# Building an expert-block row table with one-hot products on TensorE in place of scatters to DRAM, in a two-layer hybrid mixture-of-experts kernel

**Profile.** One profiled execution on the slowest core, in us unless ns is written; L12 is line 12 of the kernel. 1 busy time (PEld: TensorE's weight loads), 2 busy tenths in 40 slices (PEclk: granted clock), 3 DMA queues, 4 the chain that ended last, 5 costly groups with the idle time before them and its releaser, 6 DMA issues. The chain is left out here.

```text
span 3582.0 us, 43728 instructions
## 1 busy us (share of the span) xinstructions
PE 3009.7 (84%) x15207; PEld 2295.4 (64%) x15207; DVE 2092.8 (58%) x2149; ACT 1657.4 (46%) x1764; POOL 928.3 (26%) x754
## 2 busy tenths in 40 slices
PE   7869999999979759999999941878878599999992
PEld 2269696988948527877777731434445387777781
DVE  6741323232132448988888867242234598888886
ACT  5432222222221107878888731113321388778781
POOL 0000000000000053466665610012300434666540
PEclk9979999999989689999999975888987799999996
DMA  9732021111042319999999964100012599999995
GB/s 323 251 137 71 30 60 47 54 48 53 13 145 84 117 59 357 401 373 380 389 387 382 389 278 201 50 5 0 0 53 87 191 383 362 365 369 375 354 355 229
DMA packets 193033, 735.20 MB, mean 205 GB/s; under 512 B 35030, under 2 KB 73128, under 8 KB 133416
## 3 DMA queue, kind: packets, MB, share of 16 engines
q1 hardware_dynamic: 144732, 641.42, 47.8%
q0 software_dynamic: 44032, 84.06, 6.1%
q10 hardware_dynamic: 4176, 8.39, 0.6%
HBM read 711.32 MB, written 89.52 MB: 224 GB/s over the span
## 5 line engine op out<-in xcount | busy, mean ns | idle before, releaser
L1325 DVE TENSOR_TENSOR gu_lo<-raw_gu,gu_hi 128x2048 fp32r<-128x2048 f32 x288 | 659.8, 2292 | 118.7 <-ACT gu_hi L1267 116.8
L1267 ACT ACTIVATE gu_hi<-raw_gu 128x2048 fp32r<-128x2048 f32 x288 | 551.9, 1917 | 263.4 <-DMA raw_gu<-in_exp_w_gu 263.1
L80 PE MATMUL bank<-gu_hi,xT_hi 128*128 128x512 f32 x1152 | 469.0, 407 | 6.1 <-DVE gu_lo L1325 6.1
L82 PE MATMUL bank<-gu_hi,xT_lo 128*128 128x512 f32 x1152 | 456.8, 397 | 0.0
L81 PE MATMUL bank<-gu_lo,xT_hi 128*128 128x512 f32 x1152 | 455.7, 396 | 0.0
L80 PE MATMUL bank<-w_hi,hT_hi 128*128 128x256 f32 x1536 | 438.3, 285 | 17.2 <-issue 10.1
L82 PE MATMUL bank<-w_hi,hT_lo 128*128 128x256 f32 x1536 | 434.1, 283 | 0.0
L81 PE MATMUL bank<-w_lo,hT_hi 128*128 128x256 f32 x1536 | 431.0, 281 | 0.0
L1162 POOL DMA_INDIRECT rows<-h,from_row x144 | 327.7, 2276 | 122.5 <-POOL from_row L1159 120.8
L1329 DVE TENSOR_TENSOR down_lo<-raw_down,down_hi 128x2048 fp32r<-128x2048 f32 x144 | 330.1, 2292 | 38.7 <-ACT down_hi L1271 25.5
L879 POOL MEMSET nowhere<- 128x224 uint32 (+1 forms) x2 | 0.5, 270 | 1351.2 <-POOLq L192 1351.2
(11 more groups left out here) (272 smaller groups left out, 5321.2 us busy)
## 6 DMA issues: line engine op xcount, KB each, us to landing
raw_gu<-in_exp_w_gu SPq DMA_DIRECT2D x288, 1024.0 KB, 15.3
raw_down<-in_exp_w_down SPq DMA_DIRECT2D x144, 1024.0 KB, 14.9
ring<-in_ada_w SPq DMA_DIRECT2D x24, 2048.0 KB, 9.8
picked<-y SPq DMA_DIRECT2D x20, 2048.0 KB, 15.2
w<-in_ret_w_in SPq DMA_DIRECT2D x32, 1024.0 KB, 5.8
raw_wo<-in_ret_w_o SPq DMA_DIRECT2D x8, 1024.0 KB, 5.0
raw_oT<-oT SPq DMA_DIRECT2D x4, 1536.0 KB, 7.8
h<-h SPq DMA_DIRECT2D x10, 512.0 KB, 2.6
```

What stands on the lines that cost most here:

```text
L80: pe.matmul(out, hi, w_hi, start=first, stop=False)
L82: return pe.matmul(out, lo, w_hi, start=False, stop=final)
L1267: act.activation(gu_hi[:, j, s * HK:(s + 1) * HK], raw_gu[:, j, s], ACT.Copy).then_inc(gu_hi_ready[s], 1)
L1325: dve.tensor_tensor(gu_lo[:, j, at], raw_gu[:, j, s], gu_hi[:, j, at].bitcast(F32), ALU.subtract).then_inc(gu_ready[s], 1)
```

**Timings so far.**

| what | value |
|---|---|
| median of three runs | 3577.58 us (3573.07 to 3581.44) |
| the profiled execution's own time | 3583.97 us |
| its span | 3582.0 us |
| mean granted TensorE clock | 0.919 of full |
| granted clock, 1217 to 1238 us (router logits of layer 0) | 0.50 |
| granted clock, 1268 to 1320 us / 2777 to 2800 us | 0.92 / 0.99 |
| busy: PE / DVE / ACT / POOL | 84% / 58% / 46% / 26% |
| scatters of the table: count, span of one, landing from issue (median) | 80, 0.96 us, 2.3 us (2.1 for the last three of layer 0) |
| last scatter of layer 1, start | 2807.83 us |
| last residual add of `route` in layer 1 | 2797.89 to 2799.12 us |
| first transfer of `experts` in layer 1 | 2814.28 us |

**Task.**

```python
def moe_ffn(h, router_w, router_bias, w_gu, w_down, sh_gu, sh_down):
    s = jax.nn.sigmoid((h @ router_w).astype(jnp.float32))          # 64 experts
    ...
    _, eidx = lax.top_k(jnp.where(emask, sel, -jnp.inf), TOP_K)     # 8 picks a token
    w = jnp.take_along_axis(s, eidx, axis=1)
    w = w / jnp.sum(w, axis=-1, keepdims=True) * ROUTED_SCALE
    flat = eidx.reshape(-1)
    order = jnp.argsort(flat)
    tok = order // TOP_K
    sizes = jnp.bincount(flat, length=N_EXPERTS).astype(jnp.int32)
    gu = lax.ragged_dot(h[tok], w_gu, sizes)
    g, u = jnp.split(gu, 2, axis=-1)
    y = lax.ragged_dot(jax.nn.silu(g) * u, w_down, sizes)
    y = y[jnp.argsort(order)].reshape(n, TOP_K, h.shape[-1])
    routed = jnp.einsum('nkd,nk->nd', y, w.astype(y.dtype))
    gs, us = jnp.split(h @ sh_gu, 2, axis=-1)
    return routed + (jax.nn.silu(gs) * us) @ sh_down
```

**Modification.** The numbers 0 to 127 and 0 to NB-1 and each pick's number are made as constants. For each tile and pick VectorE makes two one-hot rows per token: one for the place within a block (128 wide), one for the block (NB wide), the latter multiplied by the pick number plus one. TensorE sums their products over all tiles and picks into one PSUM region, 128 x NB, which VectorE turns into the pick number and, by a shift, the token row; an unused entry becomes a number out of bounds. The table stays in SBUF.

```diff
@@ Book
-        self.table_dram = nc.dram_tensor(f"table_{name}", [self.blocks * P, 2], U32).ap()
+        self.row_of = k.sb(ctx, "row_of", [P, 2, self.blocks], U32)
@@ route, sync
-            sp.wait_ge(made, 1)
-            sp.dma_start(book.table_dram.rearrange("(p b) o -> p (b o)", p=P), nowhere[:]).then_inc(table_zeroed, 16)
@@ route, gpsimd
+            pool.iota(slot_no_i[:], [[1, P]], base=0, channel_multiplier=0).then_inc(made, 1)
+            pool.iota(block_nos_i[:], [[1, NB]], base=0, channel_multiplier=0).then_inc(made, 1)
+            pool.iota(pick_no_i[:], [[P * TOPK, n], [1, TOPK]], base=1, channel_multiplier=TOPK).then_inc(made, 1)
...
-            pool.wait_ge(table_zeroed, 16)
-            pool.wait_ge(slots_ready, 1)
-            for t in range(n):
-                for j in range(TOPK):
-                    pool.indirect_dma_start(book.table_dram, bass.IndirectOffsetOnAxis(ap=book.slot[:, t, j:j + 1], axis=0),
-                                            entry[:, t, j], None).then_inc(scattered, 16)
-            pool.wait_ge(scattered, 16 * n * TOPK)
+            pool.tensor_copy(slot_no[:], slot_no_i[:]).then_inc(numbered, 1)
+            pool.tensor_copy(block_nos[:], block_nos_i[:]).then_inc(numbered, 1)
+            pool.tensor_copy(pick_no[:], pick_no_i[:]).then_inc(numbered, 1)
@@ route, tensor, in the loop over tiles
                 if t + GU < n:
                     gate_up(t + GU)
+                pe.wait_ge(placed, t + 1)
+                for j in range(TOPK):
+                    mm = pe.matmul(table_ps, at_place[:, t, j], at_block[:, t, j], start=(t == 0 and j == 0), stop=(t == n - 1 and j == TOPK - 1))
+                mm.then_inc(table_done, 1)
                 pe.wait_ge(prodT_ready, t + 1)
@@ route, vector (multiply(0), multiply(1) move ahead of the wait on ranks_ready)
             then(dve.tensor_scalar(book.slot[:], top_slot[:], -1.0, None, ALU.add))
-            dve.sem_inc(slots_ready, 1)
+            dve.tensor_scalar(place_i[:], book.slot[:], P - 1, None, ALU.bitwise_and).then_inc(slots_ready, 1)
+            dve.tensor_scalar(block_i[:], book.slot[:], 7, None, ALU.logical_shift_right).then_inc(slots_ready, 1)
+            dve.wait_ge(slots_ready, 2)
+            dve.tensor_copy(place[:], place_i[:]).then_inc(slots_ready, 1)
+            dve.tensor_copy(in_block[:], block_i[:]).then_inc(slots_ready, 1)
+            dve.wait_ge(slots_ready, 4)
+            dve.wait_ge(numbered, 3)
...
+            def place_picks(i):
+                for j in range(TOPK):
+                    dve.tensor_scalar(at_place[:, i, j], slot_no[:], place[:, i, j:j + 1], None, ALU.is_equal)
+                    ins = dve.tensor_scalar(at_block[:, i, j], block_nos[:], in_block[:, i, j:j + 1], pick_no[:, i, j:j + 1], ALU.is_equal, ALU.mult)
+                ins.then_inc(placed, 1)
+
             for i, t in enumerate(tiles):
+                place_picks(i)
                 for j in range(TOPK):
                     then(dve.scalar_tensor_tensor(junk[:], pos[:, i], top_slot[:, i, j:j + 1], w[:, i], ALU.is_equal, ALU.mult,
                                                   accum_out=book.weight[:, i, j:j + 1]))
...
                 dve.tensor_tensor(x_sb[:, t], x_sb[:, t], gated[:, i % 2], ALU.add).then_inc(x_ready, 1)
+                if i == n - 1:
+                    dve.wait_ge(table_done, n)
+                    then(dve.tensor_scalar(unused[:], table_ps, 0.0, float(NOWHERE), ALU.is_equal, ALU.mult))
+                    then(dve.scalar_tensor_tensor(book.row_of[:, 1], table_ps, -1.0, unused[:], ALU.add, ALU.add))
+                    then(dve.tensor_scalar(book.row_of[:, 0], book.row_of[:, 1], 3, None, ALU.logical_shift_right))
@@ experts
-            sp.dma_start(table, book.table_dram.rearrange("(b p) o -> b p o", p=P)).then_inc(table_in, 16)
...
-            pe.wait_ge(table_f_ready, 1)
-            for way in range(2):
-                mm = pe.transpose(small_ps[:, way * book.blocks:(way + 1) * book.blocks], table_f[:, way],
-                                  ident[0:book.blocks, 0:book.blocks])
-            mm.then_inc(table_turned, 1)
...
-            dve.wait_ge(table_in, 16)
-            dve.tensor_copy(table_f.rearrange("b o p -> b p o"), table).then_inc(table_f_ready, 1)
-            dve.wait_ge(table_turned, 1)
-            dve.tensor_copy(row_of[:].rearrange("p o b -> p (o b)"), small_ps[:, 0:2 * book.blocks]).then_inc(row_of_ready, 1)
```

More of the change, by code:

```diff
@@ L819, in route @@
         block_no_i = k.sb(ctx, "block_no_i", [P, 1], I32)
-        entry = k.sb(ctx, "entry", [P, n, TOPK, 2], U32)
-        nowhere = k.sb(ctx, "nowhere", [P, NB * 2], U32)
+        slot_no_i, block_nos_i = k.sb(ctx, "slot_no_i", [P, P], I32), k.sb(ctx, "block_nos_i", [P, NB], I32)
+        pick_no_i = k.sb(ctx, "pick_no_i", [P, n, TOPK], I32)
+        slot_no, block_nos = k.sb(ctx, "slot_no", [P, P]), k.sb(ctx, "block_nos", [P, NB])
+        pick_no = k.sb(ctx, "pick_no", [P, n, TOPK])
+        place_i, block_i = k.sb(ctx, "place_i", [P, n, TOPK], U32), k.sb(ctx, "block_i", [P, n, TOPK], U32)
+        place, in_block = k.sb(ctx, "place", [P, n, TOPK]), k.sb(ctx, "in_block", [P, n, TOPK])
+        at_place = k.sb(ctx, "at_place", [P, n, TOPK, P])
+        at_block = k.sb(ctx, "at_block", [P, n, TOPK, NB])
+        unused = k.sb(ctx, "unused", [P, NB])
         s = k.sb(ctx, "s", [P, n, E])
@@ L851, in route @@
         ranks = bank[:, 1, 0:n * E].rearrange("p (t e) -> p t e", t=n)
+        table_ps = bank[:, 1, n * E:n * E + NB]
         gu_ps = [bank[:, 2 + g] for g in range(GU)]
@@ L857, in route @@
             k.sem(x) for x in ("gu_done", "silu_ready", "prod_ready", "prod_turned", "prodT_ready", "y_done", "gated_ready", "x_ready"))
-        table_zeroed, scattered, expert_out = k.sem("table_zeroed"), k.sem("scattered"), k.sem("expert_out")
+        numbered, placed, table_done, expert_out = k.sem("numbered"), k.sem("placed"), k.sem("table_done"), k.sem("expert_out")
         made, logits_ready, s_ready, mask_ready, ranks_ready, slots_ready = (
@@ L878, in _ @@
         def _(pool):
-            pool.memset(nowhere[:], NOWHERE).then_inc(made, 1)
             pool.memset(ones_bf[:], 1.0).then_inc(made, 1)
@@ L882, in _ @@
             pool.iota(block_no_i[:], [[0, 1]], base=0, channel_multiplier=1).then_inc(made, 1)
-            pool.iota(entry[:, :, :, 0], [[P, n], [0, TOPK]], base=0, channel_multiplier=1).then_inc(made, 1)
-            pool.iota(entry[:, :, :, 1], [[P * TOPK, n], [1, TOPK]], base=0, channel_multiplier=TOPK).then_inc(made, 1)
-            pool.wait_ge(made, 2)
+            pool.iota(slot_no_i[:], [[1, P]], base=0, channel_multiplier=0).then_inc(made, 1)
+            pool.iota(block_nos_i[:], [[1, NB]], base=0, channel_multiplier=0).then_inc(made, 1)
+            pool.iota(pick_no_i[:], [[P * TOPK, n], [1, TOPK]], base=1, channel_multiplier=TOPK).then_inc(made, 1)
+            pool.wait_ge(made, 6)
             pool.affine_select(out=before[:], in_=ones_bf[:], compare_op=ALU.is_gt, fill=0.0, base=0,
                                pattern=[[1, P]], channel_multiplier=-1).then_inc(made, 1)
-            pool.wait_ge(made, 7)
-            pool.wait_ge(table_zeroed, 16)
-            pool.wait_ge(slots_ready, 1)
-            for t in range(n):
-                for j in range(TOPK):
-                    pool.indirect_dma_start(book.table_dram, bass.IndirectOffsetOnAxis(ap=book.slot[:, t, j:j + 1], axis=0),
-                                            entry[:, t, j], None).then_inc(scattered, 16)
-            pool.wait_ge(scattered, 16 * n * TOPK)
+            pool.tensor_copy(slot_no[:], slot_no_i[:]).then_inc(numbered, 1)
+            pool.tensor_copy(block_nos[:], block_nos_i[:]).then_inc(numbered, 1)
+            pool.tensor_copy(pick_no[:], pick_no_i[:]).then_inc(numbered, 1)
         @block.tensor
@@ L1005, in _, with multiply @@
             then(dve.tensor_copy(block_no[:], block_no_i[:]))
+            def multiply(t):
+                dve.wait_ge(silu_ready, t + 1)
+                if t >= 2:
+                    dve.wait_ge(prod_turned, t - 1)
+                dve.tensor_tensor(prod[:, t % 2], act_g[:, t % GU], gu_ps[t % GU][:, FF:2 * FF], ALU.mult).then_inc(prod_ready, 1)
+            multiply(0)
+            multiply(1)
             dve.wait_ge(ranks_ready, 1)
@@ L1032, in _ @@
             then(dve.tensor_copy(book.last_pair[:, 1:2], pairs_f[:]))
[L1034 to L1041, removed]
-            dve.wait_ge(gate_in, 16 * len(streams))
+            dve.wait_ge(gate_in, 16 * len(streams))
+            def place_picks(i):
[3 more added lines that the diff above has]
+                ins.then_inc(placed, 1)
             for i, t in enumerate(tiles):
+                place_picks(i)
                 for j in range(TOPK):
@@ L1076, in experts @@
         y = k.sb(ctx, "y", [P, 2, D])
-        table = y[0:book.blocks, 0, 0:2 * P].bitcast(U32).rearrange("b (p o) -> b p o", o=2)
```

(5 more changed lines are left out.)

**After the run.** The kernel now needs 0.93% more time.

| | before | after |
|---|---|---|
| median | 3580.75 us (5 runs) | 3612.95 us (5 runs) |
| ratio | | 1.0093, 95% interval 1.0072 to 1.0114 |
| profiled execution, own time / span | 3583.97 / 3582.0 us | 3611.32 / 3609.6 us |
| VectorE's first routing operation to its last, layer 0 / 1 | 72.3 / 51.8 us | 106.2 / 79.0 us |
| from there to the first transfer of `experts`, layer 0 / 1 | 17.3 / 15.2 us | 1.3 / 1.1 us |

The kernel became slower by 32 us in the medians and by 27.6 us in the two profiled spans. `gated` is VectorE's product of a tile's result with its gate, `xT_lo` the first thing that VectorE makes of the gathered token rows in `experts`.

A forecast was written before the change was run, and what follows sets the result against it. The lengthened VectorE and TensorE chain was taken to end routing, 10 us later in layer 0 and 7.7 in layer 1; less 3.1 us for earlier gathers, 14.7 us slower, shaded a little to 3591 us, range 3581 to 3602.

The forecast's parts named there:

- Direction, and that the scatters are replaced by a longer chain: End of routing, both layers: added work on the chain that then ends last makes the kernel 14.7 us slower; chance 0.73.
- the 11 to 12 us by which the scatters overhung it: End of routing: scatters outlast the rest by 12 us in layer 0, 11 in layer 1, all that removing them can give.
- The late tile at 10.6 us: Last three tiles of each layer's routing: 2.5 + 2.8 + 1.8 + 3.5 = 10.6 us each, 5.3 more than before.
- TensorE's clock: Routing stage: the clock could fall as TensorE waits more, adding several us.
- One-hots, the comparisons by which VectorE marks a pick's place and block, at 0.17 us each: VectorE in routing: 16 more operations a tile at 0.17 us back to back, 2.8 us a tile.
- Table products at 0.22 us each at full clock: TensorE in routing: eight more 128x64 products a tile at 0.22 us each, 1.8 us a tile.
- The gap behind the last scatter: End of layer 0's routing: scatters end 1321.2, landing about 2.1 us, stage end near 1322.3, first expert transfer 1327.5.
- The gathers of token rows earlier by 1.8 and 1.3 us: Start of the expert stage: dropping the table's reload and turn gives about 1.8 and 1.3 us, 3.1 us less.
- The strongest way to the other side: Routing end: much of the 5 to 6 us gap is scatters landing, one-hots take 0.12 us; layers about break even, 3575 us.

**Why the prediction had the direction right and the size wrong.**

The main cause of the measured outcome is where the new work stands. In each of the last three tiles of a layer, the late tiles, TensorE's down products stand behind this tile's table products, these wait for VectorE's one-hots, and VectorE starts the one-hots only after the previous tile's residual add, so all of these follow one another. A late tile went from 5.2 to 14.2 us in layer 0 and from 5.2 to 13.5 us in layer 1. With the table products moved behind the same tile's down products, and nothing else changed, the late tile of layer 0 took 8.7 us and the kernel 3568.65 us in place of 3612.95, 0.33% below the kernel before. A part of the lengthened tile is TensorE's clock: with dummy products in TensorE's wait, and the order left as it was, the clock stayed up and the six late tiles took 13 us less.

Point by point:

- **Direction, and that the scatters are replaced by a longer chain: right.** The forecast was that the added work lies on the chain that ends the stage and outweighs the 11 to 12 us by which the scatters overhung it. Keeping the scatters and the reload beside all the added work gave 3612.12 us, the same as without them, so with that chain their removal gave nothing that the total could show. It is not that their removal is worth nothing: with the table products moved, the stages ended sooner than with the scatters, and the kernel was faster than before.
- **The late tile at 10.6 us: wrong, and this is the step that failed.** The prediction summed 2.5 us for the two wide VectorE operations, 2.8 for the one-hots, 1.8 for the table products and 3.5 for the down products. Measured in layer 0 were 2.4, 3.56, 3.55 and 4.0 to 4.7 us, and a tile of 14.2 us. The forecast was too low by 3.6 us for each late tile of layer 0 and by 2.9 for each of layer 1, 19 us in all.
- **Within it, TensorE's clock: named as a risk of "several us" and left out of the sum; it was the largest part, 13 of the 19 us.** After 5.9 us of standing still the granted clock was 0.50, the 1.2 GHz level, through the table products and came back during the down products. The same eight products took 1.77 us at 1.0 in the early tiles. With six dummy products put into that wait the clock stayed at 1.0, the late tile fell to 11.7 us in layer 0 and 11.6 in layer 1, and the kernel took 3592.61 us, 20 us less; 13 of the 20 show in the late tiles. In the kernel before, TensorE waited only 1.2 to 1.5 us a late tile and kept 1.0. The Trainium skill, page "TensorE: Matmul & The Clock Gate", section "Why this matters for your kernels", states that idle gaps between bursts of matmuls can send the clock back to half. The traces agree: 0.50 behind the waits of 5.9 us, 1.0 behind those of 1.2 to 1.5 us.
- **One-hots, the comparisons by which VectorE marks a pick's place and block, at 0.17 us each: too low.** They took 0.20 us (128 wide, one pointer scalar) and 0.25 us (112 wide, two) from start to start, 0.8 us more a tile, 5 us over the late tiles. The nearest row was 0.25 us for a 64-wide compare; the discount taken for running back to back was too large.
- **Table products at 0.22 us each at full clock: right.** 0.22 us each at full clock, 0.44 at half.
- **The gap behind the last scatter: wrong in the other direction.** The prediction let the stage end when the last scatter lands, 2.1 us after its issue, and took the following 5 us for the next stage's own start, which would stay. The change cut the time from VectorE's last routing operation to the first transfer from 17.3 to 1.3 us in layer 0 and from 15.2 to 1.1 in layer 1, 3.9 and 3.3 us more than that reading allows. With the scatters kept, but ended 20 us before the last work of the stage, the gap was 1.3 us too. So a stage starts in 1.3 us, and about 5 us lie between the last scatter's record and the end of the stage, where the prediction had about 1. What fills them is not shown: the last three scatters landed a median of 2.1 us after their issue, and the profile shows the DMA engines moving nothing in the last 4 us of that stage. The Trainium skill, page "DMA: Bandwidth & Descriptors", section "Anatomy of one DMA — SWDGE (gpsimd) path", puts the fixed cost of such a transfer at about 2.0 us, most of it the receipt of the write. The landings of the scatters, 2.1 to 2.3 us, agree; the end of the stage came about 4 us after the last of them.
- **The gathers of token rows earlier by 1.8 and 1.3 us, as no table is read back: about right**, 2.0 and 2.1 us.
- **"The strongest way to the other side", one-hots of 0.12 us and a balance near 3575 us: did not come.** Its first half, that much of the 5 to 6 us behind the last scatter would go, was true as to the size: the gap shrank to 1.3 us. The one-hots took 0.20 and 0.25 us. VectorE's work alone was harmless beside the scatters: with the one-hots added, no products or waits on them, and the scatters still ending the stage, the kernel took 3580.24 us, ratio 1.0009.

In sum: 14.7 us forecast, 19 more from the late tiles, 7 less from the gap, 1 less from the gathers and about 1 more in small terms give the 27 us seen between the two traces. The error at the gap ran against the one at the late tile; without that luck the forecast would have been off by 7 us more. The medians differ by 32 us, with an interval of 26 to 41, so 27 lies within it.

**What to carry to other kernels.**

New work whose result is needed only at the end of a stage must not be waited for in the middle of it: put it behind the work that the engines hand to each other. Here it then cost a little less than the scatters that it replaced. When such a wait is priced, ask how long TensorE will stand still in it, and price what follows at half clock if the wait grows as it did here, from 1 to 6 us. A stage that a train of scatters ended lasted about 4 us beyond their last landing; compare with a stage end that has none before the gap is called a fixed cost.

**What the runs showed of the hardware that was not expected.**

- Filling a wait made the kernel faster: six unused float32 products in each late tile, 5.3 us of TensorE time, took the kernel from 3612.95 to 3592.61 us, 13 us of it in the late tiles, where the granted clock stayed at 1.0.
- The time of a narrow float32 product did not follow its width: at half clock 0.43 us at 64 columns (20.71 us for 48 products) and 0.44 us at 96 and 112 columns (3.5 us for eight).
- About 5 us passed between the end of GpSimd's last scatter record and the end of the stage, though the last three scatters landed a median of 2.1 us after their issue.
- A fall of the clock need not cost anything: with the one-hots alone added, the down products of one tile ran at a granted clock of 0.54 after a wait of 5.2 us and took 6.68 us in place of 3.67, and that tile, in which VectorE was the busy engine, was no longer than the others (8.8 us).
